# Diagonal 64-wide blocks for levels 1 to 5 of a triangular inverse, and two granules between levels

## What was changed

Levels 1 to 5 multiply and subtract the two 64-wide diagonal blocks of every head apart; level 6 is as before. Every 128x128 product becomes two of 64x64, every subtraction over 128 partitions two over 64, and the semaphore counts follow (31 instead of 21 for each head group). TensorE, ScalarE and VectorE put `level_gap` granules between levels: two after levels 1 to 5 of the first head group and after 1 and 2 of the second, otherwise one.

```diff
+        def level_gap(hg, l):
+
+            return 2 if l < 3 or (hg == 0 and l < 6) else 1
...
+            def mm4_halves(bank, lhs, rhs):
+                for k in range(4):
+                    for g in range(2):
+                        o = slice(64 * g, 64 * g + 64)
+                        mm = pe.matmul(bank[o, k * P + 64 * g:k * P + 64 * g + 64], lhs(k)[o, o], rhs(k)[o, o],
+                                       start=True, stop=True)
+                return mm
...
                 for l in range(1, 7):
+                    product = mm4_halves if l < 6 else mm4
...
-                        mm4(b, lambda k: U(LM_)[:, k], lambda k: U(M_)[:, k]).then_inc(S("t1_ready"), 1)
+                        product(b, lambda k: U(LM_)[:, k], lambda k: U(M_)[:, k]).then_inc(S("t1_ready"), 1)
...
-                            mm4(b, lambda k: U(MT_)[:, k], lambda k: U(T_)[:, k]).then_inc(S("p_ready"), 1)
+                            product(b, lambda k: U(MT_)[:, k], lambda k: U(T_)[:, k]).then_inc(S("p_ready"), 1)
...
-                        mm4(b, lambda k: U(T_)[:, k], lambda k: U(MT_)[:, k]).then_inc(S("p_ready"), 1)
-                    beside()
+                        product(b, lambda k: U(T_)[:, k], lambda k: U(MT_)[:, k]).then_inc(S("p_ready"), 1)
+                    beside(level_gap(hg, l))
...
# ScalarE
-                    beside(2 if l == 1 else 1)
+                    beside(level_gap(hg, l - 1))
...
# VectorE
-                    beside(2 if l == 1 else 1)
+                    beside(level_gap(hg, l - 1))
...
-                            tt(unit(t, M_), unit(t, M_), four(side[2 + t][:]), sub, inv)
-                        dve.wait_ge(S("p_ready"), ready + 2)
-                        tt(unit(t, MT_), unit(t, MT_), four(side[t][:]), sub, inv)
+                            for g in range(2):
+                                o = slice(64 * g, 64 * g + 64)
+                                x = unit(t, M_)[o, :, o]
+                                tt(x, x, four(side[2 + t][:])[o, :, o], sub, inv)
+                            dve.wait_ge(S("p_ready"), ready + 2)
+                            for g in range(2):
+                                o = slice(64 * g, 64 * g + 64)
+                                x = unit(t, MT_)[o, :, o]
+                                tt(x, x, four(side[t][:])[o, :, o], sub, inv)
+                        else:
+                            dve.wait_ge(S("p_ready"), ready + 2)
+                            tt(unit(t, MT_), unit(t, MT_), four(side[t][:]), sub, inv)
```

More of the change, by code:

```diff
@@ L713, in _ @@
                 for l in range(1, 7):
+                    product = mm4_halves if l < 6 else mm4
                     for t in range(TT):
                         U = lambda k, t=t: unit(t, k)
-                        pe.wait_ge(S(f"inv_step{t}"), 21 * hg + 4 + 3 * (l - 1) + 1)
+                        pe.wait_ge(S(f"inv_step{t}"), 31 * hg + 4 + 5 * (l - 1) + 1)
                         b = claim(side[t], f"T_done{t}", 6 * hg + l)
-                        mm4(b, lambda k: U(LM_)[:, k], lambda k: U(M_)[:, k]).then_inc(S("t1_ready"), 1)
+                        product(b, lambda k: U(LM_)[:, k], lambda k: U(M_)[:, k]).then_inc(S("t1_ready"), 1)
                     for t in range(TT):
@@ L722, in _ @@
                         if l < 6:
-                            b = claim(side[2 + t], f"inv_step{t}", 21 * hg + 4 + 3 * (l - 1) + 2)
-                            mm4(b, lambda k: U(MT_)[:, k], lambda k: U(T_)[:, k]).then_inc(S("p_ready"), 1)
-                        b = claim(side[t], f"inv_step{t}", 21 * hg + 4 + 3 * (l - 1) + (3 if l < 6 else 2))
-                        mm4(b, lambda k: U(T_)[:, k], lambda k: U(MT_)[:, k]).then_inc(S("p_ready"), 1)
-                    beside()
+                            b = claim(side[2 + t], f"inv_step{t}", 31 * hg + 4 + 5 * (l - 1) + 3)
+                            product(b, lambda k: U(MT_)[:, k], lambda k: U(T_)[:, k]).then_inc(S("p_ready"), 1)
+                        b = claim(side[t], f"inv_step{t}", 31 * hg + 4 + 5 * (l - 1) + (5 if l < 6 else 2))
+                        product(b, lambda k: U(T_)[:, k], lambda k: U(MT_)[:, k]).then_inc(S("p_ready"), 1)
+                    beside(level_gap(hg, l))
                 U0, U1 = (lambda k: unit(0, k)), (lambda k: unit(1, k))
@@ L2030, in _ @@
                     dve.wait_ge(S("LT_done"), n + 1)
-                    dve.wait_ge(S(inv), 21 * hg + 1)
+                    dve.wait_ge(S(inv), 31 * hg + 1)
                     tt(unit(t, M_), unit(t, T_), heads4(ident), add, inv)
                     stt(unit(t, LM_), unit(t, LT_), -1.0, heads4(mask(3)), mult, mult, inv)
-                    dve.wait_ge(S(inv), 21 * hg + 3)
+                    dve.wait_ge(S(inv), 31 * hg + 3)
                     tt(unit(t, MT_), unit(t, LM_), heads4(ident), add, inv)
                 def masked(l, t):
-                    dve.wait_ge(S(f"inv_step{t}"), 21 * hg + 4 + 3 * (l - 1))
+                    dve.wait_ge(S(f"inv_step{t}"), 31 * hg + 4 + 5 * (l - 1))
                     tt(unit(t, LM_), unit(t, LT_), heads4(mask(3 + l)), mult, f"inv_step{t}")
```

## What the kernel has to compute

```python
GDN_CHUNK = 64
...
def gated_delta_rule(q, k, v, g, beta):
    ...
    c = GDN_CHUNK
    n = s // c
    ...
    lower = jnp.where(strict, jnp.einsum("bhncd,bhnkd->bhnck", kb, k) * decay, 0.0)
    tmat = lower + jnp.eye(c, dtype=f32)
    solve = functools.partial(lax.linalg.triangular_solve, left_side=True, lower=True,
                              unit_diagonal=True)
    u = solve(tmat, v * beta[..., None])
    w = solve(tmat, kb * jnp.exp(g)[..., None])
    ...
```

## Baseline

| what | value |
|---|---|
| time, median of 3 runs | 3015.19 us (3011.47 to 3016.48) |
| profiled execution | 3012.33 us, span 3010.6 us |
| TensorE matmul busy | 2929.1 us (97%) |
| TensorE weight load busy | 2429.7 us (81%) |
| VectorE busy | 1650.2 us (55%) |
| ScalarE busy | 1411.4 us (47%) |
| chain that ended last | PE 92%, DVE 4%, ACT 3% |
| all matmuls of line 670 (720 records) | 86.6 us busy, 187.8 to 376.9 us |
| granted TensorE clock, 100 to 400 us | 1.00 |

### Its profile

The page is one execution under the profiler, slowest core; times in us unless marked ns, Lnnn a source line. Parts: engine busy times, 40 slices in busy tenths (PEclk is TensorE's granted clock), DMA queues, the critical chain, the costliest instruction groups (busy, mean ns, idle before and its releaser), DMA issues.

```text
span 3010.6 us, 36311 instructions
## 1 busy us (share of the span) xinstructions
PE 2929.1 (97%) x14538; PEld 2429.7 (81%) x14538; DVE 1650.2 (55%) x2038; ACT 1411.4 (47%) x1802; POOL 25.3 (1%) x43
## 2 busy tenths in 40 slices
PE   8999999999999999999999999999999999999998
PEld 7878877788888888878887788888888877787876
DVE  5775655554544454564445555444445575776545
ACT  5544376544444444454446454444444454354444
POOL 0000000000000000000000000000000001000000
PEclk9999999999999999999999999999999998999999
DMA  6532245565555565555552555555555644344543
GB/s 234 181 126 85 85 153 186 170 196 194 183 194 194 184 195 191 187 181 185 192 185 85 202 181 189 189 193 190 192 194 181 200 150 137 116 155 155 193 160 126
DMA packets 255842, 516.77 MB, mean 172 GB/s; under 512 B 8528, under 2 KB 8752, under 8 KB 254688
## 3 DMA queue, kind: packets, MB, share of 16 engines
q1 hardware_dynamic: 252896, 501.61, 50.5%
q0 software_dynamic: 2816, 13.33, 1.3%
HBM read 511.76 MB, written 2.10 MB: 171 GB/s over the span
## 4 chain that ended last, share of the span: by engine, by line
PE 92%; DVE 4%; ACT 3%; issue 1%; DMA 0%; SPq 0%; ACTq 0%; DVEq 0%
PE acc L474 83%; PE side L670 2%; ACT ar L1118 1%; DVE ar L1806 1%; DVE wlo L1818 1%; PE side L536 1%; PE side L781 1%; PE side L927 1%; PE side L565 1%; ACT whi L1129 0%; DVE ar L1809 0%; PE side L929 0%; DMA raw<-in_ev_w_in 0%; ACT L1118 0%; PE side L938 0%
## 5 line engine op out<-in xcount | busy, mean ns | idle before, releaser
L1818 DVE TENSOR_TENSOR wlo<-raw,whi 128x1024 fp32r<-128x1024 f32 x948 | 1154.5, 1224 | 1176.8 <-ACT whi L1129 1176.2
L1129 ACT ACTIVATE whi<-raw 128x1024 fp32r<-128x1024 f32 x948 | 997.8, 1060 | 1211.4 <-PE acc L474 1210.7
L474 PE MATMUL acc<-whi,xh 128*128 128x512 f32 x3008 | 825.8, 397 | 7.7 <-ACT whi L1129 4.2
L474 PE MATMUL acc<-whi,xl 128*128 128x512 f32 x3008 | 809.9, 391 | 0.0
L474 PE MATMUL acc<-wlo,xh 128*128 128x512 f32 x3008 | 808.1, 391 | 0.1
L474 PEld LDWEIGHTS acc<-whi,xl 128*128 128x128 f32 x3008 | 568.4, 189 | 120.6
L474 PEld LDWEIGHTS acc<-wlo,xh 128*128 128x128 f32 x3008 | 567.6, 189 | 120.0 <-DVE wlo L1818 0.5
L474 PEld LDWEIGHTS acc<-whi,xh 128*128 128x128 f32 x3008 | 558.7, 189 | 120.2 <-DVE xl L1809 5.0
L474 PE MATMUL acc<-whi,hTh 128*128 128x512 f32 x784 | 211.6, 392 | 5.8 <-DVE ar L1806 3.1
L474 PE MATMUL acc<-whi,hTl 128*128 128x512 f32 x784 | 210.5, 390 | 0.0
L474 PE MATMUL acc<-wlo,hTh 128*128 128x512 f32 x784 | 210.3, 390 | 0.1
(11 more groups left out here) (261 smaller groups left out, 1260.1 us busy)
## 6 DMA issues: line engine op xcount, KB each, us to landing
raw<-in_ffn_w_gate SPq DMA_DIRECT2D x88, 1024.0 KB, 5.2
raw<-in_ffn_w_up SPq DMA_DIRECT2D x88, 1024.0 KB, 5.1
raw<-in_ffn_w_down SPq DMA_DIRECT2D x88, 1024.0 KB, 5.0
raw<-in_ev_w_in SPq DMA_DIRECT2D x56, 1024.0 KB, 5.1
raw<-in_od_w_in SPq DMA_DIRECT2D x48, 1024.0 KB, 5.1
raw<-in_w_in SPq DMA_DIRECT2D x32, 1024.0 KB, 5.4
raw<-in_ev_w_out SPq DMA_DIRECT2D x16, 1024.0 KB, 5.0
raw<-in_od_w_out SPq DMA_DIRECT2D x16, 1024.0 KB, 5.0
```

What stands on the lines that cost most here:

```text
L474: mm = pe.matmul(acc[2 * pair + t][:], x[:, k0 + j, t * P:t * P + P], w[:, ring, j], start=start and j == 0, stop=stop and j == 1)
L1129: act.activation(whi[:, place % RING], raw_granule(place), ACT.Copy).then_inc(S("hi_done"), 1)
L1818: dve.tensor_tensor(wlo[:, place % RING], raw_granule(place), whi[:, place % RING].bitcast(F32), ALU.subtract).then_inc(S("lo_done"), 1)
```

## A guess before measuring

The prediction took TensorE as the bound where the change acts: 23 us freed, about 15 us left after waits for ScalarE, then VectorE and tail costs, 13 to 16 us saved in sum. It predicted 3001 us, between 2994 and 3009.

## Timing with the edit

The edit hardly moved the run time (-0.17%).

The kernel after takes 3008.95 us (median of 20 runs, 3007.12 to 3011.98) beside 3014.09 us before (20 runs, 3011.47 to 3016.74): ratio 0.9983, 95% interval 0.9976 to 0.999. It is 5.1 us faster, where the forecast was 14 us. The profiled execution has a span of 3005.4 us.

What follows compares the result with a forecast made beforehand.

Steps and rivals of the forecast that it cites:

- 23 us less 7 to 9 and less up to 2: TensorE freed 23 us over ten levels, less waits of 0.7 to 0.9 us a level, less up to 2 us behind the inverse.
- TensorE runs its levels without a gap and saves about 2.3 us in each: In ten levels, 96 64-wide records take 3.1 us where 48 128-wide ones took 5.38 us, freeing 2.3 us each.
- ScalarE's copy makes TensorE wait 0.7 to 0.9 us in each level: Within a level, ScalarE finishes whi before copying the first product, so TensorE stands 0.7 to 0.9 us.
- A subtraction of 64x256 takes 0.40 us: VectorE's split subtractions in the levels: estimated 0.40 us each, so 0.16 us more for each of four pairs.
- With two granules in a gap this is hidden.: Between levels with two granules, VectorE's extra 0.16 us for each of four pairs costs nothing.
- The granules are only moved: Granules between levels change place while their number stays; no cost was given for this.
- In levels 3 to 5 of the second group the chain may cost some tenths each.: With one granule there, VectorE's subtractions and mask end close to TensorE's need, perhaps costing some tenths of a us each.
- The thinner tail costs up to 2 us.: Behind the inverse, seven granules fewer cover the last normalisation and the next attention's start: up to 2 us.
- The rival of the forecast: Half-partition operations and semaphore steps lengthen each level's chain 3 us past its cover: 3022 us; slower by over 0.2%, chance 0.04.

## Looking back

### Why the forecast of 14 us was right on TensorE and wrong in the sum

The forecast was 3001 us and the kernel took 3008.95 us, 5.1 us less than before instead of 13 to 16 (the forecast's own terms, 23 us less 7 to 9 and less up to 2, give 12 to 16). The main cause is that VectorE's subtractions, split in two, hold PSUM banks longer and delay the sum that ScalarE waits for, and TensorE meets this delay in places that the forecast did not look at. With undivided subtractions and all else as changed (which puts old values of the bank outside the blocks), the kernel took 3002.89 us, 6.1 of the missing 9 us less; with one granule between all levels as before, dividing the subtractions alone raised the time from 3000.0 to 3009.31 us; with divided ones and the wider gaps, but the `ev_sb` transposes moved one granule away from the levels, it took 3002.55 us; with this move and undivided subtractions, 2998.85 us.

- **TensorE runs its levels without a gap and saves about 2.3 us in each.** Right. An undisturbed level went from 5.38 to 3.71 us, of which 0.55 us is a wait, so 2.2 us of work are saved. With only the matmuls in halves, the kernel took 3000.0 us, 13.9 us less than before.
- **ScalarE's copy makes TensorE wait 0.7 to 0.9 us in each level.** Right in mechanism, slightly too high in the plain case. The wait was 0.55 us in undisturbed levels. It rose to 1.71 us where ScalarE also stored a chunk of the projection, and to 2.31 us where it waited for VectorE's normalisation; together these waits were 7.0 us, as forecast.
- **A subtraction of 64x256 takes 0.40 us.** It took 0.44 us, so each of the four pairs costs 0.24 us more instead of 0.16, and a level's eight take 1.0 us more than the four of before. The Trainium skill says in "VectorE: DVE Perf Modes", section "Why `tensor_reduce` can't reduce along partition axis", that the engine streams along the free dimension and that each partition lane is independent. This agrees with the trace: on 128 partitions an operation of this kind on 256 elements is as long as on 64 (416 and 419 ns on average), so half the partitions did not shorten it, only the halved row did, from 0.64 to 0.44 us, and there are twice as many. Two rows of the kernel after, with their mean ns behind the comma:

```profile
L1819 DVE TENSOR_TENSOR ar<-ar,side 64x256 f32<-64x256 f32 x80 | 33.5, 419 | 3.6 <-PE side L681 1.2
L1819 DVE TENSOR_TENSOR grow<-side,u 128x256 f32<-128x256 f32 x16 | 6.0, 416 | 0.0
```

- **"With two granules in a gap this is hidden."** This step failed. It looked at the next level as the only reader of VectorE's result. But transposes of the projection stand directly behind three levels, ahead of the gap's granules, and take the banks that VectorE is reading. TensorE waited 6.3 us there; before, it waited 1.3 us at the projection's transposes, 0.5 us of it behind a level. "The granules are only moved" missed that granules carry such work: one group stood behind a level before, three after.
- **In levels 3 to 5 of the second group the chain may cost some tenths each.** Mis-sized. The ordinary waits were 0.15 to 0.25 us, but level 5 waited 2.31 us (1.56 to 1.58 us with undivided subtractions), because a normalisation was queued on VectorE behind the subtractions and ScalarE waited for it ahead of its copy.
- **The thinner tail costs up to 2 us.** Right for the waits: the first of the attention grew from 1.62 to 3.88 us, all of its waits together from 3.5 to 4.5 us. The half clock behind the longer one was not in the term.
- **The clock was left out.** Between 180 and 432 us it never left its upper level before. After, it fell to half in four stretches of some 3.4 us, each behind a wait of TensorE of 1.8 to 3.9 us. This adds at most 6.8 us. TensorE's waits from 180 to 430 us grew by 9.8 us, which is about what the forecast allowed in all (7 to 9 us and up to 2), but only because the wider gaps removed 4.9 us of other waits for ScalarE, which makes up for the 5.0 us more at the transposes; what the trace holds beyond that is the clock. With undivided subtractions three of the four falls remain (5.1 us at most); the last two stand behind waits of 2.12 and 3.87 us, which the wider gaps alone bring too. But the kernel with its transposes moved lost more to the clock (8.6 us at most) and was still 6.4 us faster than the one without. No run isolated the clock, so how much of the 9 us it makes is not settled.

The wider gaps alone did nothing that can be measured (ratio 1.0002, 0.9993 to 1.0011). With the split subtractions the kernel took 3009.31 us with the old gaps and 3008.95 us with the new ones. What the wider gap hides in the levels it gives back at the transposes, at the start of a level (2.12 us), ahead of the attention, and by the clock behind these waits. The rival of the forecast, a chain so long that the kernel gets slower, did not come about, though its longer chain did act at some places: with split subtractions and the old gaps, undisturbed levels kept their period of 6.70 us even with one granule between them.

### What to carry to other kernels

When an engine off the critical path gets more work, list every reader and writer of the buffers that it holds, not only the next step of the same algorithm; here the loss sat with unrelated transposes that share PSUM banks. When interleaved work is moved, look at everything that rides along with it and where each piece lands. Splitting the work into diagonal blocks paid on TensorE here (3.0 instead of 5.38 us of matmuls in a level) but cost time on VectorE (1.77 instead of 1.28 us): leave the elementwise step undivided where the values outside the blocks allow it (here that needs zeros there in PSUM, which the run with undivided subtractions did not provide).

### What the runs showed of the hardware

- TensorE's granted clock fell from full to half (1.00 to 0.50, 2.4 to 1.2 GHz) after waits of only 1.8 to 3.9 us, in the kernel after four times for about 3.4 us each. With split subtractions and the old gaps, 64 records of 64-wide matmuls took 3.62 us at half clock instead of 2.08. "TensorE: Matmul & The Clock Gate" of the Trainium skill, section "What's actually happening", says that a gate passes all or half of the clock pulses, by how busy the array has been of late; the trace agrees with both levels.
- The same wait did not always do it: the kernel before kept the full clock after a wait of 2.11 us, the kernel after lost it behind the same 2.11 us; a wait of 2.31 us was followed by a fall with the old gaps, by none in the kernel after; two waits of 1.78 and 0.20 us were followed by a fall with split subtractions and the old gaps, by none with only the matmuls in halves. A small wait can cost more than its length, and one cannot read from the wait alone whether it will.
- A 64-wide fp32 matmul record costs 31 to 33 ns and a 128-wide one 112 ns (5.38 us for 48), so two blocks of 64 take 0.55 to 0.59 of the time of one of 128.
- On VectorE a 64x256 and a 128x256 fp32 operation of two inputs, one of them in PSUM, took the same 0.42 us on average.
